# The second normalised input turned by 32x32 block transposes and a round trip through DRAM

**Profile.** One profiled execution on the slowest core, in us unless ns is written; L12 is line 12 of the kernel. 1 busy time (PEld: TensorE's weight loads), 2 busy tenths in 40 slices (PEclk: granted clock), 3 DMA queues, 4 the chain that ended last, 5 costly groups with the idle time before them and its releaser, 6 DMA issues.

```text
span 1342.2 us, 17647 instructions
## 1 busy us (share of the span) xinstructions
PE 1331.9 (99%) x6262; PEld 1104.3 (82%) x6262; DVE 781.2 (58%) x1253; ACT 507.8 (38%) x1282; POOL 531.0 (40%) x500
## 2 busy tenths in 40 slices
PE   9999999999999999999999999999999999999998
PEld 6887888888888888888888888888888888888887
DVE  6799887842779666565665752148512566134323
ACT  7455646542434444344443688311200011223100
POOL 6975424404458334041340632342067317044020
PEclk9999999999999999999999999999999999999999
DMA  6232312322203032120320332376279644122111
GB/s 240 79 102 87 109 56 79 110 100 72 75 12 84 24 92 64 31 83 22 97 58 30 114 98 88 100 237 220 94 275 412 198 126 157 55 79 63 40 47 47
DMA packets 84823, 139.51 MB, mean 104 GB/s; under 512 B 10464, under 2 KB 41472, under 8 KB 84736
## 3 DMA queue, kind: packets, MB, share of 16 engines
q10 hardware_dynamic: 40288, 75.82, 16.0%
q1 hardware_dynamic: 44448, 62.56, 15.6%
HBM read 108.84 MB, written 29.51 MB: 103 GB/s over the span
## 4 chain that ended last, share of the span: by engine, by line
PE 92%; DVE 5%; issue 1%; ACT 1%; DMA 0%; POOL 0%; SPq 0%; POOLq 0%; DVEq 0%; ACTq 0%
PE bank L1275 28%; PE bank L1280 28%; PE bank L1279 28%; PE bank L1432 2%; PE bank L1412 2%; PE bank L1399 1%; PE bank L1421 1%; DVE xc L1012 1%; PE bank L1525 1%; PE bank L1320 0%; DMA gain_mix<-in_gain_mix 0%; ACT L750 0%; DVE ibuf L1039 0%; DVE qkr L1116 0%; DVE ibuf L1028 0%
## 5 line engine op out<-in xcount | busy, mean ns | idle before, releaser
L549 POOL TENSOR_TENSOR ring<-raw,ring 128x512 fp32r<-128x512 f32 x221 | 310.5, 1405 | 727.1 <-PE bank L1280 642.8
L1275 PE MATMUL bank<-hn,ring 128*128 128x512 f32 x640 | 251.8, 393 | 1.4 <-DVE sgbuf L1000 1.2
L1280 PE MATMUL bank<-hn,ring 128*128 128x512 f32 x640 | 249.4, 390 | 0.0
L1279 PE MATMUL bank<-hn,ring 128*128 128x512 f32 x640 | 249.2, 389 | 0.0
L1275 PE MATMUL bank<-ring,hn 128*128 128x512 f32 x576 | 232.6, 404 | 0.2 <-POOL ring L549 0.2
L1280 PE MATMUL bank<-ring,hn 128*128 128x512 f32 x576 | 225.8, 392 | 0.0
L1279 PE MATMUL bank<-ring,hn 128*128 128x512 f32 x576 | 225.2, 391 | 0.0
L553 POOL TENSOR_SCALAR ring<-raw 128x512 fp32r<-128x512 f32 x221 | 183.5, 830 | 7.9 <-DMA raw<-in_w_rnn_s 7.8
L1275 PEld LDWEIGHTS bank<-hn,ring 128*128 128x128 f32 x640 | 120.2, 188 | 26.7 <-DVE sgbuf L1000 1.6
L1280 PEld LDWEIGHTS bank<-hn,ring 128*128 128x128 f32 x640 | 120.1, 188 | 25.3
L1279 PEld LDWEIGHTS bank<-hn,ring 128*128 128x128 f32 x640 | 120.3, 188 | 24.0
(11 more groups left out here) (181 smaller groups left out, 2153.7 us busy)
## 6 DMA issues: line engine op xcount, KB each, us to landing
raw<-in_w_tail_s SPq DMA_DIRECT2D x104, 256.0 KB, 2.7
g_in<-gate_dram ACTq DMA_DIRECT2D x48, 256.0 KB, 4.4
raw<-in_w_rnn_s SPq DMA_DIRECT2D x45, 256.0 KB, 2.6
raw<-in_w_qkv_s SPq DMA_DIRECT2D x48, 192.0 KB, 2.5
gate_dram<-g_out ACTq DMA_DIRECT2D x32, 256.0 KB, 2.1
raw<-in_w_qkv_s SPq DMA_DIRECT2D x48, 128.0 KB, 2.2
o_dram<-o_buf ACTq DMA_DIRECT2D x48, 128.0 KB, 1.8
o_in<-o_dram ACTq DMA_DIRECT2D x12, 512.0 KB, 3.5
```

The lines of the kernel that those rows point to most:

```text
L549: nc.gpsimd.tensor_tensor(ring[:, ring_slot(p), 1], raw[:, p % RAW], ring[:, ring_slot(p), 0].bitcast(F32), ALU.subtract).then_inc(w_ready, 1)
L1275: ins = T.matmul(out, lhs[0], rhs[0], start=first, stop=False)
L1279: T.matmul(out, lhs[0], rhs[1], start=False, stop=False)
L1280: return T.matmul(out, lhs[1], rhs[0], start=False, stop=last)
```

**Timings so far.**

| what | value |
|---|---|
| median of three runs | 1344.43 us |
| span of the profiled execution | 1342.2 us |
| the profiled execution's own time | one of the three, 1344.31 to 1344.99 us |
| TensorE matmul busy | 1331.9 us (99%) |
| VectorE busy | 781.2 us (58%) |
| ScalarE busy | 507.8 us (38%) |
| mean DMA traffic | 104 GB/s |
| stretch of the `w_out` product's right half to the end | 1183 to 1342.2 us |

**Computes.**

```python
    x = x + jnp.einsum('bsd,de->bse', merged, w_out[layer])

    pe = jnp.einsum('bsk,kd->bsd', p[layer], w_ple[layer])
    pg = jax.nn.sigmoid(jnp.einsum('bsd,de->bse', rms_norm(x, norm_ple[layer]), w_ple_gate[layer]) + b_ple_gate[layer])
    x = x + pg * pe
```

**Patch.** The 64 TensorE transposes go. VectorE turns each 32x32 block of `xg` in place; ScalarE's queue stores the tile with four DMAs into DRAM, block by block, ScalarE waits for them, and one DMA loads the tile back with the blocks in turned order into `xgT`. `xg` and `xgT` are one buffer each; the DRAM tensor has two. The copy to `m_hi` and the subtraction to `m_lo` read `xgT` in SBUF, one instruction of 128x1024 each in place of two of 128x512 from PSUM, and come one tile after the normalisation, not two.

```diff
-        xg = [at("xg0", [P, D], F32, X + 40960), at("xg1", [P, D], F32, H + 45056)]
+        xg = at("xg", [P, D], F32, X + 40960)
+        xgT = at("xgT", [P, KD, P], F32, H + 45056)
...
+        xgt_dram = nc.dram_tensor("xgt_dram", (2, D // QUAD, QUAD, QUADS, QUAD), F32, kind="Internal").ap()
...
+            def turn_xg(t):
+
+                squares = xgt_dram[t % 2]
+                act.wait_ge(xg_done, t + 1)
+                for i in range(QUADS):
+                    act.dma_start(squares[:, :, i].rearrange("b i j -> i b j"),
+                                  xg[i * QUAD:(i + 1) * QUAD].rearrange("p (b j) -> p b j", j=QUAD)
+                                  ).then_inc(xg_out, 16)
+                act.wait_ge(xg_out, 16 * QUADS * (t + 1))
+                if t >= 1:
+                    act.wait_ge(xgT_lo_done, t)
+                act.dma_start(xgT[:], squares.rearrange("(k b) i a j -> (b i) k (a j)", b=QUADS)
+                              ).then_inc(xgT_in, 16)
...
-                act.wait_ge(xgT_done, t + 1)
-                for b in range(2):
-                    nc.scalar.activation(m_hi[:, 4 * b:4 * b + 4, t * P:(t + 1) * P],
-                                         bank[4 + b][:].rearrange("p (k q) -> p k q", k=4),
-                                         ACT.Copy).then_inc(xgT_hi_done, 1)
+                act.wait_ge(xgT_in, 16 * (t + 1))
+                nc.scalar.activation(m_hi[:, :, t * P:(t + 1) * P], xgT[:], ACT.Copy).then_inc(xgT_hi_done, 1)
...
-                if t >= 2:
-                    xgT_hi(t - 2)
+                if t >= 1:
+                    xgT_hi(t - 1)
+                turn_xg(t)
...
-                if i < 2:
-                    xgT_hi(NT - 2 + i)
+                if i == 1:
+                    xgT_hi(NT - 1)
...
-                    if t >= 2:
-                        xgT_lo(t - 2)
-                    if t >= 2:
-                        dve.wait_ge(xgT_done, t - 1)
-                    V.scalar_tensor_tensor(xg[t % 2][:], x2[t][:], rstd_x[:, t:t + 1], gain_ple[:],
-                                           ALU.mult, ALU.mult).then_inc(xg_done, 1)
+                    if t >= 1:
+                        xgT_lo(t - 1)
+                        dve.wait_ge(xg_out, 16 * QUADS * t)
+                    link(V.scalar_tensor_tensor(xg[:], x2[t][:], rstd_x[:, t:t + 1], gain_ple[:],
+                                                ALU.mult, ALU.mult))
+                    V.transpose(xg[:], xg[:]).then_inc(xg_done, 1)
...
-                if i < 2:
-                    xgT_lo(NT - 2 + i)
+                if i == 1:
+                    xgT_lo(NT - 1)
...
-                if eh == 1 and t >= 2:
-                    if t == 2:
-                        pe.wait_ge(stat_set, 1)
-                    xg_transposes(t - 2)
...
-                    pe.wait_ge(xgT_lo_done, 2 * t + 2)
+                    pe.wait_ge(xgT_lo_done, t + 1)
...
-                if eh == 0 and t < 2:
-                    xg_transposes(NT - 2 + t)
```

More of the change, by code:

```diff
@@ L35 @@
 CLASSES = (1, 4, 8)
+QUAD = 32
+QUADS = P // QUAD
 OFF_Z_RNN = RNN
@@ L442, in build_layer @@
         xg_done = sem("xg_done")
-        xgT_done = sem("xgT_done")
+        xg_out = sem("xg_out")
+        xgT_in = sem("xgT_in")
         xgT_hi_done = sem("xgT_hi_done")
@@ L1204, in xgT_lo @@
             def xgT_lo(t):
[L1205 to L1210, removed]
+                dve.wait_ge(xgT_hi_done, t + 1)
+                V.tensor_tensor(m_lo[:, :, t * P:(t + 1) * P], xgT[:], m_hi[:, :, t * P:(t + 1) * P].bitcast(F32),
+                                ALU.subtract).then_inc(xgT_lo_done, 1)
             for i in range(2 * NT):
@@ L1518, in natural @@
                         ins.then_inc(w_used, 1)
[L1520 to L1526, removed]
             for i in range(2 * NT):
```

**After the run.** Run time went up by 3.9%.

The kernel with the change takes 1397.21 us (median of 4 runs, 1395.81 to 1398.03) against 1344.71 us for the kernel before in the same session: 52.5 us more, a ratio of 1.0389 with a 95% interval of 1.0375 to 1.0404. The forecast was 1436 us, in a range from 1395 to 1500.

The account below looks back on a forecast made before the run. TensorE sets the end but falls behind a serial store-load ring of about 19 us a tile: 1187 + 8 x 19 = 1339 us, then 94 us after gate tile 2, 1 for the bank and 2 between span and time: 1436 us, range 1395 to 1500.

Parts of the forecast that it names:

- The transposes that go away are worth 8 us at best: On TensorE, eight removed groups of transposes of 1.04 us each give back at most 8 us, to about 1336 us.
- Store, load, copy, subtraction, scaling and block transpose form one ring: With one xg and one xgT, these steps run serially from tile to tile, a period of about 19 us.
- The pieces on the chip take 5.0 us a tile: Copy through scaling 3.65 us, plus a block transpose put at 1.28 us: 5.0 us a tile without the transfers.
- The store takes 9 us: Store of xg to DRAM: 4096 packets of 128 bytes, 3.5 us doubled to 7, plus 1.8 of landing, about 9 us.
- The doubling for scattered writes: In the store to DRAM, the 3.5 us of packet time was doubled to 7 us because the writes are scattered.
- a landing: In the store to DRAM, 1.8 us of landing was added to the 7 us, making about 9 us.
- The load takes 4.8 us: Load back into xgT, 512 KB in 512-byte pieces: 4.8 us, above the 3.5 us of o_in in long rows.
- The last subtraction ends near 1339 us: Last m_lo ready near 1187 + 8 x 19 = 1339 us; only gate tiles 0 to 2 run ahead; 94 us follow.
- Not slower if store and load take under 3.5 us, a period under 8.6 us: Strongest way to not slower: with such a ring the removed transposes leave 1336 us; faster 0.03, same 0.01.

**Why the prediction was right in direction and mechanism, and 39 us too high.**

**Main cause of the measured outcome.** The change puts a DMA store and a DMA load into a ring of waits (store, load, copy, subtraction, scaling, block transpose, next store) that has one buffer, a lag of one tile, and an engine that stands waiting between the two. A tile then takes 13.9 us on average, while its product takes TensorE about 5.4 us (24 matmuls, one every 0.226 us), and TensorE runs out of free result banks: from 1184 us on it waits 45.2 us for banks that VectorE has not emptied. With the round trip left out, and all else of the change in place, the kernel took 1342.8 us in place of 1397.2. With the very same transfers, but two buffers, a lag of two tiles and the load issued a turn later, it took 1354.7; with the store in long rows of 4 KB besides, 1339.2, faster than before by 0.43% (this store leaves the tile in another order, so it prices the scatter and does not replace it). With the buffers and the lag alone, ScalarE still waiting for each store, it took 1369.1. So of the distance from 1397.2 down to 1339.2 us, in this order of edits, 28.1 us belong to the buffers with their lag, 14.4 to ScalarE's wait between store and load, and 15.5 to the store in 4096 pieces (made alone, the edit to long rows took 18.5 us away).

The measured time lies only 2.2 us above the lower end of the range from 1395 to 1500 us: the width of the range held it, not the sum.

Point by point:

- *The transposes that go away are worth 8 us at best.* Right as a bound. The change could not show it, since TensorE waited anyway; the kernel with two buffers, a later load and a store in long rows, where the round trip is all but off the path, gave back 5.6 us (1344.9 to 1339.2).
- *Store, load, copy, subtraction, scaling and block transpose form one ring.* Right; the chain of waits lists exactly these pieces for every tile.
- *The pieces on the chip take 5.0 us a tile.* Right while the transfers are there. From the first scaling (1187.5 us) to the end of the last subtraction (1298.6) it is 111.1 us; less 39.5 us of stores and 31.3 us of loads that leaves 40.3 us, 5.04 a tile. The block transpose, put at 1.28 us, took 1.25. Without transfers a turn of the ring took 6.5 us, as the next tile's add, square and root joined it.
- *The store takes 9 us.* **This is the term that failed.** The stores took 4.41 us in five of the eight tiles and 5.6 to 6.2 in three, 4.94 on average. Its first part, 256 packets for each engine at 13.5 ns, was nearly right: 12.3 ns was measured, 3.15 us. Two steps on top of it were wrong. The doubling for scattered writes had no row behind it, and 128-byte writes proved no slower than the small reads. And 1.8 us was added as a landing, although in its row this is the whole time of a 128 KB store from issue to landing, its movement included. The four DMAs are issued one after the other over 2.26 us and the first packets move meanwhile: 4.41 us is less than 3.15 and 1.8 together.
- *The load takes 4.8 us.* 31.3 / 8 = 3.9 us was measured, near the 3.5 us of the long-row load that was seen before, to which 1.3 us had been added.
- *The last subtraction ends near 1339 us, gate tiles 0 to 2 (the first three of the 16 half tiles of gate products) run ahead of it, and 94 us follow.* The structure was right: the last subtraction ended at 1298.6 us, TensorE resumed with the second product of gate tile 2, and from its gate's add to the end took 94.0 us. Gate tile 2 itself hardly ran ahead: it waited 10.3 us for the bank that the first gate add frees and started at 1288.8 us. What moved the end was the ring's length: 8 x (9 - 4.94) = 32.5 and 8 x (4.8 - 3.9) = 7.2 us make 39.7, against a miss of 1436 - 1397.2 = 38.8 us.
- *Not slower if store and load take under 3.5 us, a period under 8.6 us.* They took 8.85, and even the long-row store with its load took 6.7 on average. The condition was also too loose by the prediction's own sum: 1187 us, eight periods of 8.6 and the 97 us behind them make 1353 us, not 1336. With the round trip left out a tile took 6.9 us on average (55.4 us for eight), and the kernel still took 1342.8 us: TensorE waited 3.8 us there for a bank that VectorE's first gate add frees, and that add stands behind the last block transpose.

A rule on this is in the Trainium skill, "DMA: Bandwidth & Descriptors", section "Rules for kernel authors": issue a DMA early, compute, and wait on its semaphore late. The runs agree: with the wait for a store, and the load behind it, put a turn later, 14.4 us went away with no byte fewer.

**What to carry to other kernels.**

A detour through DRAM in a pipelined loop is priced by the ring it closes: add up every piece from one use of the buffer to the next, and compare the sum with the time of the engine that sets the end. If the ring is longer, look at buffers, lag and the place of the waits first; here they were worth 42.5 us, and the small pieces of the store 15.5 to 18.5. What ran beside a transfer joins the ring when the transfer goes. For the size, take the time per packet from the nearest row and add nothing that no row shows; a row's time from issue to landing already has the movement in it. Where four DMAs were issued in a row, issue, movement and landing overlapped.

**What the runs showed of the hardware.**

A store in small pieces was slow to issue. A DMA of 1024 pieces of 128 bytes held ScalarE's queue for 0.31 to 0.33 us when it was the first and for 0.58 to 0.77 us when another was ahead of it, and in the kernel with two buffers, a lag of two tiles and the load a turn later for up to 2.07 us; a DMA of 128 rows of 4 KB, four times the bytes, took 0.33 to 0.59.

The load of the second tile, in the DMA view of the change between 1209.3 and 1213 us:

```profile
q10 hardware_dynamic: 1040, 0.52, 48.7%
```

A packet of 512 bytes took 0.487 x 16 x 3.7 us / 1040 = 27.7 ns. A packet of 128 bytes took 12.3 ns in a store of the change (4160 packets, 71.3% of 16 engines for 4.5 us). So the small ones, written to DRAM, moved 10.4 bytes per ns and engine, the larger, read from it, 18.5. The Trainium skill, "DMA: Bandwidth & Descriptors", section "Specifications", puts the least transfer for line rate at 512 bytes and says that below it the engine reads, modifies and writes. The lower rate agrees, as far as a store can be set beside a load. A read of the destination is not seen in the profile's counters: HBM reads rose from 108.84 to 113.04 MB, by 4.20 MB, and the eight loads alone are 4.19 MB.

Three stores of the change took 5.6 to 6.2 us and not 4.4. Those at 1190 and 1232 us ran beside weight loads. That at 1260.5 us ran beside none, but beside one packet of instructions (DMA view, 1260.5 to 1266.2 us; the first line gives GB/s in 40 slices):

```profile
GB/s 0 0 0 0 0 0 113 209 190 159 191 211 219 207 176 299 205 201 196 165 126 183 201 199 187 60 13 13 13 12 11 12 11 11 2 0 0 0 0 0
...
q8 instruction: 1, 0.02, 1.1%
```

This packet took 0.011 x 16 x 5.7 us = 1.0 us of one engine. The last 1.1 us of the store moved at 11 to 13 GB/s, about the 10.4 of one engine. So the store ended late because about one engine was still at work on its share. That the instructions had held this engine up fits the time but is not shown, since the view does not name engines.

The clock fell in the stalls and mostly cost nothing. From 1183 to 1299.3 us TensorE was busy for 71.0 us at a mean granted clock of 0.77; for the same products and its transposes the kernel before took 65.0 us, at full clock. But the ring set the time there, and not TensorE. These are later stretches of the kernel with the change (TensorE, its weight loads, VectorE, ScalarE and GpSimd busy, then the granted clock, 1.00 being 2.4 GHz and 0.50 being 1.2):

```profile
1288.00:1294.00 6.00, 5.22 (x12) 4.13 (x13) 1.24 (x3) 1.08 (x1) 0.00 (x0) 0.50 0.57 97
1294.00:1299.00 5.00, 3.14 (x13) 2.21 (x11) 1.59 (x2) 2.41 (x4) 0.00 (x0) 0.96 0.32 94
1299.00:1394.00 95.00, 90.07 (x396) 74.27 (x396) 29.84 (x46) 8.85 (x14) 9.17 (x9) 1.00 0.13 48
```

Gate tile 2 began at the lower level, and TensorE had then still to wait 2.1 us for VectorE, so the slower products took only time that it would have waited; by the restart the clock was full. In the kernel with two buffers and a lag of two tiles, ScalarE still waiting for each store, the restart itself came at the lower level:

```profile
1262.00:1275.00 13.00, 9.02 (x29) 6.90 (x29) 6.24 (x8) 5.07 (x6) 0.00 (x0) 0.76 0.25 81
```

There the last stretch, from VectorE's first product with the gate to the end, took 98.0 us, against 95.3 in the kernel with the change: the first 13 matmuls behind the restart took 5.9 us, 0.43 us from one to the next and not 0.23. About 2.7 us is the price of the clock.
